# Values and gates of the retention as one 4 KB row load into four slots

**Trace summary.** The page is one execution under the profiler, slowest core; times in us unless marked ns, Lnnn a source line. Parts: engine busy times, 40 slices in busy tenths (PEclk is TensorE's granted clock), DMA queues, the critical chain, the costliest instruction groups (busy, mean ns, idle before and its releaser), DMA issues.

```text
span 1787.1 us, 22143 instructions; the slowest of 8 cores (1754.1 to 1787.1 us)
## 1 busy us (share of the span) xinstructions
PE 1715.7 (96%) x8681; PEld 1435.9 (80%) x8681; DVE 867.1 (49%) x1300; ACT 549.1 (31%) x843; POOL 539.8 (30%) x471
## 2 busy tenths in 40 slices
PE   7899999999999999889999999999999999889997
PEld 1688888888788887888888888888888888778886
DVE  0644453666523322678722225565642222469982
ACT  1432232111224111223322223434321111268872
POOL 0432332111111212233234443333321111147863
PEclk9788899999999999999999999999999999989999
DMA  8444455666565666889655554666654444766631
GB/s 272 143 146 157 139 165 173 221 221 216 166 193 165 181 181 185 243 232 246 205 186 166 165 179 143 194 195 193 178 179 122 124 124 130 211 221 236 224 126 47
DMA packets 174935, 321.43 MB, mean 180 GB/s; under 512 B 13168, under 2 KB 95216, under 8 KB 173808
## 3 DMA queue, kind: packets, MB, share of 16 engines
q1 hardware_dynamic: 174256, 317.92, 57.4%
q0 software_dynamic: 576, 2.10, 0.4%
HBM read 214.59 MB, written 105.38 MB: 179 GB/s over the span
## 4 chain that ended last, share of the span: by engine, by line
PE 84%; DVE 5%; DMA 5%; ACT 2%; issue 2%; SPq 1%; POOL 1%; DVEq 0%; ACTq 0%; POOLq 0%
PE ps L1411 68%; DMA vg_in<-vg 3%; PE ps L2035 2%; PE ps L1386 2%; PE ps L2048 2%; PE ps L2036 2%; PE ps L2007 1%; PE ps L578 1%; DVE amax L2147 1%; PE ps L1396 1%; ACT prob L2114 1%; PE ps L817 1%; PE ps L1776 1%; PE ps L1788 1%; PE ps L1790 1%
## 5 line engine op out<-in xcount | busy, mean ns | idle before, releaser
L1411 PE MATMUL ps<-whi,a_hi 128*128 128x512 f32 x1824 | 578.3, 399 | 9.1 <-DVE a_lo L1267 7.4
L1411 PE MATMUL ps<-wlo,a_hi 128*128 128x512 f32 x1824 | 569.9, 394 | 0.0
L1411 PE MATMUL ps<-whi,a_lo 128*128 128x512 f32 x1824 | 569.7, 394 | 0.0
L1411 PEld LDWEIGHTS ps<-wlo,a_hi 128*128 128x128 f32 x1824 | 348.3, 191 | 72.9
L1411 PEld LDWEIGHTS ps<-whi,a_lo 128*128 128x128 f32 x1824 | 348.4, 191 | 72.8
L1411 PEld LDWEIGHTS ps<-whi,a_hi 128*128 128x128 f32 x1824 | 342.0, 191 | 78.8 <-DVE a_lo L1267 5.8
L1167 ACT ACTIVATE a_hi<-a_raw 128x1024 fp32r<-128x1024 f32 x114 | 120.4, 1056 | 435.1 <-DVE a_raw L1260 251.8
L1056 POOL TENSOR_TENSOR wlo<-w_raw,whi 128x1024 fp32r<-128x1024 f32 x48 | 118.0, 2458 | 348.1 <-ACT whi L1063 348.0
L1267 DVE TENSOR_TENSOR a_lo<-a_raw,a_hi 128x1024 fp32r<-128x1024 f32 x114 | 164.6, 1444 | 89.1 <-ACT a_hi L1167 89.0
L1296 DVE COPY y_out<-ps 128x512 f32<-128x512 f32 (+1 forms) x54 | 46.9, 869 | 297.2 <-ACT y_out L1180 160.0
L1083 POOL TENSOR_TENSOR y_out<-t_cos,t_sin 128x1024 f32<-128x1024 f32 x38 | 93.9, 2471 | 251.6 <-DVE t_sin L1288 251.6
(11 more groups left out here) (183 smaller groups left out, 1858.4 us busy)
## 6 DMA issues: line engine op xcount, KB each, us to landing
a_raw<-hT SPq DMA_DIRECT2D x54, 512.0 KB, 5.9
x_in_s<-in_x_all SPq DMA_DIRECT2D x36, 512.0 KB, 6.4
hT<-a_raw SPq DMA_DIRECT2D x36, 512.0 KB, 3.4
k_st<-kT SPq DMA_DIRECT2D x16, 1152.0 KB, 10.4
w_raw<-in_od_w_in SPq DMA_DIRECT2D x32, 512.0 KB, 6.3
w_raw<-in_ev_w_in SPq DMA_DIRECT2D x20, 512.0 KB, 6.6
qk<-y_out SPq DMA_DIRECT2D x18, 512.0 KB, 4.4
vg<-y_out SPq DMA_DIRECT2D x18, 512.0 KB, 3.0
```

The lines of the kernel that those rows point to most:

```text
L1411: mm = e.matmul(y_ps[j][:, b, :], a[:, k, :], w[:, k, b * HB:(b + 1) * HB], start=(k == 0 and a is a_hi[j] and w is hi), stop=(k == KC - 1 ...
```

**Starting point.**

| | before |
|---|---|
| median time | 1780.7 us |
| lowest time | 1774.52 us |
| profiled execution, its own time | 1788.9 us |
| its span (slowest core) | 1787.1 us |
| spans of the 8 cores | 1754.1 to 1787.1 us |
| TensorE matmul busy | 1715.7 us, 96% |
| VectorE busy | 867.1 us, 49% |
| `vg_in<-vg` in the chain that ended last | 3% of the span |

**Computes.**

```python
def step(s, inp):                       # one chunk, 4 heads, dk = dv = 128
    qc, kc, vc = inp
    sc = jnp.einsum('bhid,bhjd->bhij', qc, kc) * intra
    o = jnp.einsum('bhij,bhjv->bhiv', sc, vc) + jnp.einsum('bhid,bhdv->bhiv', qc * q_dec, s)
    s = s * c_dec + jnp.einsum('bhjd,bhjv->bhdv', kc * k_dec, vc)
    return s, o
...
ret = from_heads(head_layernorm(o_f + o_b)) * jax.nn.silu(g_r)
pool = pool_mix(p, pool_w, pool_scale) * jax.nn.silu(g_p)
y = jnp.concatenate([ret, pool], axis=-1) @ w_out
```

**Change tried.**

`vg_in` gets four slots instead of two, and slot `c % 4` holds v and gate of chunk `c`. One load of whole 4 KB rows replaces the two of 2 KB half rows. Chunks 0 and 1 are loaded ahead of the loop; body `a` asks for chunk `a+2` behind the pooling input of chunk `a+2`, once the gate multiply of chunk `a-2`, the last reader of that slot, is done. The load of the backward state keeps its place and its wait. Each slot has one semaphore, for the readers of v and of the gate alike. Buffers placed behind `vg_in` move up by 8 KB a partition.

```diff
+VG_SLOTS = 4
-        vg_in = sb("vg_in", [P, 2, D], at=ret)
+        vg_in = sb("vg_in", [P, VG_SLOTS, D], at=ret)
...
-            def load_v(c, j):
-                e.dma_start(vg_in[:, j, 0:HB], vg0[c, :, 0:HB]).then_inc(s_vr_in[j], 16)
-
-            def next_v(a, j):
+            def load_vg(c):
+                e.dma_start(vg_in[:, c % VG_SLOTS, :], vg0[c]).then_inc(s_vg_in[c % VG_SLOTS], 16)
+
+            def next_back(a, j):
 
                 e.wait_ge(s_f_o, a)
-                load_v(a + 1, 1 - j)
                 load_back(a + 1, 1 - j)
...
-            load_v(0, 0)
+            load_vg(0)
             load_qk(e, 1, 1)
-            load_v(1, 1)
+            load_vg(1)
...
                 if a == 1:
-                    next_v(a, j)
+                    next_back(a, j)
...
-                if has(a, 0, NT):
+                if has(a, 0, NT - 2):
                     if has(a, 2, NT):
                         e.wait_ge(s_f_mixr, a - 1)
-                    e.dma_start(vg_in[:, j, HB:], vg0[a, :, HB:]).then_inc(s_gr_in[j], 16)
+                    load_vg(a + 2)
                 if has(a, 2, NT - 1):
-                    next_v(a, j)
+                    next_back(a, j)
...
-                    e.wait_ge(s_gr_in[j], 8 * (a - j))
                     ge(e, s_f_rTT, a - 2 if has(a, 3, NT + 2) else 0)
+                    e.wait_ge(s_vg_in[(a - 2) % VG_SLOTS], 16 * ((a - 2) // VG_SLOTS + 1))
...
-                    e.wait_ge(s_vr_in[j], 8 * (a - j) + 16)
+                    e.wait_ge(s_vg_in[a % VG_SLOTS], 16 * (a // VG_SLOTS + 1))
```

More of the change, by code:

```diff
@@ L1459, in build @@
         s_pg_in = [sem(f"s_pg_in{j}") for j in range(2)]
-        s_vr_in = [sem(f"s_vr_in{j}") for j in range(2)]
-        s_gr_in = [sem(f"s_gr_in{j}") for j in range(2)]
+        s_vg_in = [sem(f"s_vg_in{x}") for x in range(VG_SLOTS)]
         s_bs_in = [sem(f"s_bs_in{j}") for j in range(2)]
@@ L1673, in body @@
                         .then_inc(s_f_on, 1)
-                    e.wait_ge(s_gr_in[j], 8 * (a - j))
                     ge(e, s_f_rTT, a - 2 if has(a, 3, NT + 2) else 0)
+                    e.wait_ge(s_vg_in[(a - 2) % VG_SLOTS], 16 * ((a - 2) // VG_SLOTS + 1))
                     e.wait_ge(s_f_on, a - 1)
                     e.tensor_tensor(mix[:, 0:RH, :], o_norm[:, :, :],
-                                    vg_in[:, j, HB:].rearrange("p (h n) -> p h n", n=P), ALU.mult)\
+                                    vg_in[:, (a - 2) % VG_SLOTS, HB:].rearrange("p (h n) -> p h n", n=P), ALU.mult)\
                         .then_inc(s_f_mixr, 1)
@@ L1773, in body @@
                     e.wait_ge(s_f_k, a + 1)
-                    e.wait_ge(s_vr_in[j], 8 * (a - j) + 16)
+                    e.wait_ge(s_vg_in[a % VG_SLOTS], 16 * (a // VG_SLOTS + 1))
                     for h in range(RH):
-                        mm = e.matmul(U_ps[:, h, :], k_scaled[:, j, h, :], vg_in[:, j, h * P:(h + 1) * P],
+                        mm = e.matmul(U_ps[:, h, :], k_scaled[:, j, h, :], vg_in[:, a % VG_SLOTS, h * P:(h + 1) * P],
                                       start=True, stop=True)
@@ L1787, in body @@
                     for h in range(RH):
-                        e.matmul(o_ps[:, h, :], sc_masked[:, i, h, :], vg_in[:, i, h * P:(h + 1) * P],
+                        e.matmul(o_ps[:, h, :], sc_masked[:, i, h, :], vg_in[:, (a - 1) % VG_SLOTS, h * P:(h + 1) * P],
                                  start=True, stop=False)
```

**After the run.** New time over old: 0.9951, so close to no change.

Measured side by side in 20 executions each, the median went from 1776.93 to 1773.36 us; the ratio of the change to before is 0.9951, with a 95% interval of 0.9929 to 0.9972. A second comparison on another chip gave 0.9868 (0.9815 to 0.9922). In about half of the others, with either kernel, some pair of cores loses TensorE clock for a while and the execution ends some 14 us later, which blurs both ratios; in executions without that, over all chips, the changed kernel's median was 1761.4 us and that of the kernel before 1777.1 us.

What follows compares the result with a forecast made beforehand. In the retention VectorE was to limit next, DMA close behind; 12 us from 14 chunks plus 3 to 5 us from the first chunks, less about 2, made 14 us, so 1766 us, range 1755 to 1778.

Steps and rivals of the forecast that it cites:

- The cause: Retention: TensorE's state update waits for v, asked for only after the previous chunk's output; 15.9 us in ten waits go.
- The next limit: Retention after the change: VectorE's own cycle, with its wait on GpSimd's rstd, 8.79 us a chunk, DMA close behind.
- the forecast's figure for TensorE: Retention: TensorE without the waits for v needs about 9.1 us a chunk, somewhat less if the clock no longer falls.
- The feared contention of DMA: Retention: DMA engines, 0.85 busy, stay the limit; other loads land late, time stays or rises to about 1785 us; no separate chance.
- the steady term: Retention, fourth to eighteenth update: 14 chunks go from 9.97 to 9.1 us each, giving 12 us.
- that of the first chunks: First retention chunks: their own waits give 3 to 5 us, of which larger first loads take back about 2.
- the two larger loads ahead of the loop: Ahead of the loop: 512 KB more before the first backward state, an estimated 2 us if all of it shows.

**Why the prediction was right, and where its terms were off.**

**The cause was named rightly: v was asked for too late.** In the kernel before, TensorE waited 15.9 us on the slowest core for v, in ten of 18 chunks, because SyncE issued the load only when the output of the chunk before was done. One such wait stands in the chain that ended last before the change: the output of the chunk before was done at 815.5 us, SyncE asked for the gates (815.48) and, 0.37 us behind them, for v (815.85), which landed 6.86 us later and only then let the state update go (start us, us, what):

```profile
815.48 0.33 SPq L1594
815.85 6.86 DMA vg_in<-vg
822.84 1.38 PE ps L1776 x8
824.22 0.43 PE ps L1788 x2
...
827.61 0.22 PE ps L1788 x2
```

With whole rows asked for two chunks ahead, that wait is gone (1.1 us is left on one core of eight). What does it is the early asking: two half-row loads in the early place left at most 1.4 us of waits for v on a core and took the stretch of the retention, from the first `head_sum` to the last, to 158.7 us as a mean of the 8 cores, while one whole-row load in the old place kept 9.3 to 19.3 us of waits and stood at 164.1 us; the kernel before took 171.7 us on the same chip and the change, in its two runs, 156.3 and 156.4 us. The parts overlap: alone, asking early is worth 13.0 us (171.7 less 158.7) and the whole row 7.6 us, together about 15.3 us. Each of these is one profile, and two profiles of the kernel before differ by 4.1 us, so the parts are good to a few us.

**The next limit was rightly named, but its size was misread.** The forecast named VectorE as the next limit, read its own cycle as 8.79 us a chunk from two starts of `head_sum`, and took 9.1 us for the chunk that would result; that 9.1 is TensorE's pace of 9.97 us a chunk, read over 14 chunks, less all 15.9 us of its waits spread over 18 (by the 13.8 us that fell into the 14 it would be 9.0). The chunk settled at 9.28 us on all 8 cores. The misread step is that the pair of rows began with a `head_sum` that had waited for TensorE. In such a chunk `head_mean` takes 0.17 us; in the steady cycle it runs beside GpSimd's `gate_scaled` and takes 0.74 us. That difference of 0.57 us is what the forecast missed; 0.49 us of it shows in the cycle (9.28 less 8.79). The trace of the kernel before had the right figure one chunk further on (VectorE's timeline: start us, us, engine and line, instruction, and idle time before it):

```profile
797.98 0.69 DVE L1646 TENSOR_REDUCE head_sum<-ps 128x4 f32<-128x512 f32 x1 [3.24 <-PE ps L1791]
798.71 0.17 DVE L1648 TENSOR_SCALAR head_mean<-head_sum 128x4 f32<-128x4 f32 x1
...
806.69 0.68 DVE L1646 TENSOR_REDUCE head_sum<-ps 128x4 f32<-128x512 f32 x1
807.41 0.74 DVE L1648 TENSOR_SCALAR head_mean<-head_sum 128x4 f32<-128x4 f32 x1
...
815.97 0.68 DVE L1646 TENSOR_REDUCE head_sum<-ps 128x4 f32<-128x512 f32 x1
```

From 806.69 to 815.97 is 9.28 us. Where v came in time the kernel before already ran at this pace: on core 4 seven chunks in a row, from 767.05 to 831.99 us, took 9.27 or 9.28 us. What the change removes is the chunks of 12 to 15 us between. The kernel after shows the same two durations of `head_mean`, and a second case:

```profile
736.16 0.17 DVE L1647 TENSOR_SCALAR head_mean<-head_sum 128x4 f32<-128x4 f32 x1
...
744.87 0.74 DVE L1647 TENSOR_SCALAR head_mean<-head_sum 128x4 f32<-128x4 f32 x1
...
750.56 1.52 DVE L1671 TENSOR_TENSOR o_norm<-o_cent,head_rstd 128x512 f32<-128x512 f32 x1 [0.80 <-POOL head_rstd L1708]
...
852.60 0.69 DVE L1671 TENSOR_TENSOR o_norm<-o_cent,head_rstd 128x512 f32<-128x512 f32 x1 [0.80 <-POOL head_rstd L1708]
```

and of GpSimd:

```profile
744.31 1.27 POOL L1703 TENSOR_TENSOR gate_scaled<-pg_in,pool_scale_s 128x512 f32<-128x512 f32 x1 [2.06 <-DVE mix L1683]
...
750.50 1.04 POOL L1697 TENSOR_TENSOR k_scaled<-qk_in,k_dec 128x512 f32<-128x512 f32 x1
```

`o_norm` at 750.56 runs beside `k_scaled` and takes 1.52 us; at 852.60, when the last `k_scaled` is long done, it takes 0.69 us. Over the 8 cores its median is 1.52 us in the 115 cases that overlap a `k_scaled`, and it takes 0.68 to 0.69 us in the 29 that do not. So about 1.4 us of the 9.28 (0.83 and 0.57) goes with GpSimd working at the same time; no run took GpSimd's two multiplies away to see the cycle without them. The Trainium skill, GPSIMD Engine Reference, section 1 (Specifications), says that GpSimd's SBUF interfaces are shared with VectorE, with contention for VectorE instructions that have two SBUF inputs or run in a two-port mode. The trace agrees: `o_norm` reads two SBUF tensors. That the tiny `head_mean` is of the other kind is not shown by these rows.

**VectorE as the limit was then tested.** With the multiply `o_norm` taken out of VectorE, most chunks fell from 9.28 to 8.45 us, and TensorE was busy 50.00 of 50 us on the core read. The limit is VectorE's cycle in order, with its 0.80 us of idle time for GpSimd's reciprocal deviation in it. The run also corrects the forecast's figure for TensorE: 9.1 us a chunk without its waits for v was too high, since 8.45 us is what TensorE needs at full clock. In the kernel before some matmuls behind the waits ran at a lower clock, as in the rows above, where two matmuls of L1788 stand for 0.43 us at 824.22, with 0.50 of the full clock granted from 824 to 826 us (the lower of its two levels, 1.2 GHz), and for 0.22 us at 827.61; the stretches granted 0.94 and 0.97 there show 1.00 after the change. So 9.1 lies near the measured 9.28 by luck: both figures it stood between were off, TensorE's 9.1 too high and VectorE's 8.79 too low.

**The feared contention of DMA did not come.** The strongest way to the other side was that the DMA engines, already 0.85 busy, would stay the limit. Their share is 0.73 to 0.97 on the 8 cores after the change, at 226 to 273 GB/s in the windows read, and without `o_norm` they carried 289 GB/s on one core and reached a share of 1.00 on another. In the steady chunks all loads kept within VectorE's cycle; one store of `mixT` in an early chunk landed late, held ScalarE 8.2 us on the core shown, and made that chunk 13.0 us instead of 9.3.

**The sum came out near, by errors that offset each other.** Forecast were 12 us in the steady chunks and 2 us net in the first ones, 14 us. Measured, as means of the cores, first run against first (one chip) and second against second (two chips): 7.1 and 10.5 us in the thirteen steady steps (9.84 to 9.29 us and 10.11 to 9.30 us each), and 4.2 and 4.9 us in the first three; 11.3 and 15.3 us in all. So the steady term was too large (with 9.28 in place of 9.1 us it would have been 9.7 us: 14 times 9.97 less 9.28), and that of the first chunks too small: the two larger loads ahead of the loop, priced at 2 us, show no net cost. The forecast was also worked out on one core, while the kernel ends with its slowest. In executions without a loss of clock the mean of the 8 cores fell by 13.0 us and the execution by 15.7 us, so the narrower spread between cores gave some 2.7 us more. It came from the waits: before, the cores with 10.8 and 11.5 us of waits for v took 163.5 and 161.5 us for the stretch, and one with 18.0 us took 175.4 us; after, all 8 take 154.9 to 159.3 us.

**Why the measured median moved less than that.** In 9 of 20 executions with the change and 11 of 26 without it, a pair of cores lost clock and ended later. Like compared with like, the gain is 15.7 us without such a pair and 15.9 us with one. The change's nine such executions all stand among the 16 of the first comparison. Of the kernel before only the times were kept there. Five of 18 lie at 1780.7 us or above, and no execution with such a pair that was seen elsewhere took less than 1781.3 us; so an estimate is that at most five had one. The thirteen below have a median of 1775.6 us, the change's seven without a pair 1761.0 us, 14.6 us less. The 0.9951 thus counts more of these losses on the side of the change than on the other. That the change brings them about isn't borne out by the second chip, where none of its four executions had one and four of the other five did; for the first chip alone it stays open. The forecast of 1766 us, 14 us below the 1780.7 us on record, was met in the gain and not in the median of 1773.36 us, which these losses raised.

**What to carry to other kernels.**

Ask for a load when its buffer is free, not when the work before its use is done: a load issued a chunk earlier at the price of two more slots took nearly every wait for it away (15.9 us on the slowest core), and it also narrowed the spread between cores, which counts because the slowest core sets the time. Before trusting a row as the pace of the next limiting engine, check that its cycle did not begin with a wait, and that its instructions last as long when the engines beside them no longer pause. A longer row that merges two loads is a second, smaller gain (2 to 5 us here, once v is asked for early) and no stand-in for asking early.

**What the runs showed of the hardware.**

A short VectorE instruction can last four times as long beside GpSimd: 0.17 against 0.74 us for a 128x4 `head_mean`, and 0.69 against 1.52 us for a 128x512 multiply of two SBUF tensors, while `head_sum`, which reads its input from PSUM, kept 0.68 us beside the same `gate_scaled`.

TensorE's clock can fall in two cores of a die while the others keep theirs and all are busy. The windows of the kernel before, of core 0 and then of core 3:

```profile
180.00:200.00 20.00, 20.00 (x85) 16.86 (x84) 10.16 (x21) 6.09 (x8) 7.63 (x7) 0.81 0.45 154
200.00:220.00 20.00, 20.00 (x82) 16.78 (x81) 8.68 (x15) 4.62 (x6) 5.61 (x5) 0.81 0.51 156
220.00:240.00 20.00, 20.00 (x98) 16.69 (x97) 10.20 (x22) 7.19 (x9) 8.61 (x7) 1.00 0.41 143
```

```profile
180.00:200.00 20.00, 20.00 (x97) 16.67 (x96) 10.82 (x22) 6.91 (x9) 8.81 (x7) 1.00 0.47 162
```

Cores 0 and 1 ran at 0.81 of the full 2.4 GHz, which is neither of its two levels (1.2 and 2.4 GHz), up to about 220 us and then at full clock again, with TensorE busy throughout; cores 2 and 3 kept 1.00. With half rows asked early, cores 0 and 1 showed 0.81 from 860 to 1000 us instead, so the loss isn't tied to one place of the program. The Trainium skill, TensorE: Matmul & The Clock Gate, Part 1 (Seeing it yourself), tells of a peak-current limiter that takes a whole die to 13/16 of the clock, 0.81. The figure agrees; that the whole die goes is not what these rows show, and whether this limiter is the cause was not tried.
